# Ten fp32 products into an unread bank, eight before and two after the routing products of the expert layer

**Profile.** The page is one execution under the profiler, slowest core; times in us unless marked ns, Lnnn a source line. Parts: engine busy times, 40 slices in busy tenths (PEclk is TensorE's granted clock), DMA queues, the critical chain, the costliest instruction groups (busy, mean ns, idle before and its releaser), DMA issues.

```text
span 2738.9 us, 50257 instructions
## 1 busy us (share of the span) xinstructions
PE 2640.5 (96%) x20220; PEld 2166.7 (79%) x20220; DVE 1429.8 (52%) x2681; ACT 998.4 (36%) x1563; POOL 0.2 (0%) x4
## 2 busy tenths in 40 slices
PE   7999999999999999988899999999999999998998
PEld 7986555555555655667899979998889899987998
DVE  5752233233323333367566757666565566665665
ACT  5442122221211221235444565443444444454443
POOL 0000000000000000000000000000000000000000
PEclk9998899999999999999999999999999999999999
DMA  6456799999999999953355424554333255532552
GB/s 252 156 189 260 328 429 429 429 428 429 428 428 428 429 429 428 429 209 107 117 185 184 158 93 155 183 184 152 111 124 124 93 183 181 181 117 93 183 180 98
DMA packets 64248, 665.62 MB, mean 243 GB/s; under 512 B 7136, under 2 KB 7264, under 8 KB 8320
## 3 DMA queue, kind: packets, MB, share of 16 engines
q1 hardware_dynamic: 64128, 663.90, 62.4%
HBM read 662.82 MB, written 1.05 MB: 242 GB/s over the span
## 4 chain that ended last, share of the span: by engine, by line
PE 90%; DVE 6%; ACT 3%; issue 1%; DMA 0%; DVEq 0%; ACTq 0%; SPq 0%
PE bank L2710 17%; PE bank L272 16%; PE bank L273 15%; PE bank L274 15%; PE bank L2728 8%; PE bank L2700 5%; PE bank L2767 2%; DVE w_lo L262 2%; PE bank L2717 2%; ACT w_hi L254 2%; PE bank L1152 1%; PE bank L737 1%; PE bank L757 1%; PE bank L1160 1%; PE bank L1189 1%
## 5 line engine op out<-in xcount | busy, mean ns | idle before, releaser
L262 DVE TENSOR_TENSOR w_lo<-ring,w_hi 128x2048 fp32r<-128x2048 f32 (+1 forms) x244 | 557.4, 2284 | 306.5 <-ACT w_hi L254 306.3
L272 PE MATMUL bank<-ht_hi,w_hi 128*128 128x256 f32 x2112 | 611.2, 289 | 3.5 <-DVE w_lo L262 3.1
L273 PE MATMUL bank<-ht_lo,w_hi 128*128 128x256 f32 x2112 | 598.0, 283 | 0.0
L274 PE MATMUL bank<-ht_hi,w_lo 128*128 128x256 f32 x2112 | 597.9, 283 | 0.0
L254 ACT ACTIVATE w_hi<-ring 128x2048 fp32r<-128x2048 f32 (+1 forms) x244 | 464.2, 1902 | 306.4 <-PE bank L274 289.9
L272 PEld LDWEIGHTS bank<-ht_hi,w_hi 128*128 128x128 f32 x2112 | 405.7, 192 | 15.3 <-issue 8.6
L273 PEld LDWEIGHTS bank<-ht_lo,w_hi 128*128 128x128 f32 x2112 | 405.9, 192 | 3.5 <-issue 3.4
L274 PEld LDWEIGHTS bank<-ht_hi,w_lo 128*128 128x128 f32 x2112 | 405.4, 192 | 0.0
L2710 PE MATMUL bank<-ring,big 128*64 128x256 f32 x2048 | 239.5, 387 | 0.0
L2710 PE MATMUL bank<-moe_w,big 128*64 128x256 f32 x2048 | 235.2, 382 | 0.0
L2899 DVE TENSOR_SCALAR big<-bank,big 128x64 f32<-128x64 f32 x256 | 60.8, 279 | 333.1 <-PE bank L2717 333.1
(11 more groups left out here) (394 smaller groups left out, 4143.4 us busy)
## 6 DMA issues: line engine op xcount, KB each, us to landing
ring<-post SPq DMA_DIRECT2D x213, 1024.0 KB, 4.8
ring<-wgu SPq DMA_DIRECT2D x64, 2048.0 KB, 13.6
moe_w<-wgu SPq DMA_DIRECT2D x64, 2048.0 KB, 15.3
big<-wdn SPq DMA_DIRECT2D x32, 2048.0 KB, 17.5
moe_w<-wdn SPq DMA_DIRECT2D x32, 2048.0 KB, 16.2
ring<-pre SPq DMA_DIRECT2D x28, 1024.0 KB, 4.8
ring<-post SPq DMA_DIRECT2D x3, 768.0 KB, 4.2
con<-consts SPq DMA_DIRECT2D x1, 1427.5 KB, 13.4
```

Source lines behind the costliest of these rows:

```text
L262: dve.tensor_tensor(w_lo[:, u % SR, 0:w], ring[:, u % R, 0:w], f32(w_hi[:, u % SR, 0:w]), ALU.subtract).then_inc(ph.lo, 1)
L272: pe.matmul(out, wh, xh, start=start and k == k0, stop=False, **kw)
L273: pe.matmul(out, wh, xl, start=False, stop=False, **kw)
L274: mm = pe.matmul(out, wl, xh, start=False, stop=stop and k == k1 - 1, **kw)
```

**Timings so far.**

| what | value |
|---|---|
| median of three runs | 2742.55 us |
| profiled execution, its own time | 2740.68 us |
| profiled execution, span | 2738.9 us |
| mean granted TensorE clock | 0.982 |
| PE busy | 2640.5 us (96%) |
| DVE busy | 1429.8 us (52%) |
| share of PE in the chain that ended last | 90% |

**Task.**

```python
def moe_ffn(h, w_router, b_router, w_gate_up, b_gate_up, w_down, b_down):
    ...
    logits = (hf @ w_router).astype(jnp.float32) + b_router.astype(jnp.float32)
    top_v, top_i = lax.top_k(logits, TOP_K)
    top_w = jax.nn.softmax(top_v, axis=-1)
    ...
    def expert_block(args):
        xb, e = args
        gu = xb @ w_gate_up[e] + b_gate_up[e]
        gate = jnp.minimum(gu[:, :D_EXPERT], SWIGLU_LIMIT)
        up = jnp.clip(gu[:, D_EXPERT:], -SWIGLU_LIMIT, SWIGLU_LIMIT)
        glu = gate * jax.nn.sigmoid(SWIGLU_ALPHA * gate)
        return ((up + 1.0) * glu) @ w_down[e] + b_down[e]
```

**Modification.**

`idle_work(n)` issues n products of `ident` (128x128) and a 128x256 block of `hm` into bank 6. Eight are issued ahead of the wait for the chosen experts, two behind the routing products and ahead of the gather. Nothing reads their result: the gather writes bank 6 from its first product on with `start=True`. They wait for nothing and signal nothing.

```diff
@@ def moe_pe(pe):
+            def idle_work(n):
+                for k in range(n):
+                    pe.matmul(bank[6][:, 0:S], ident, hm[:, k % KB, :], start=True, stop=True)
+
+            idle_work(8)
             pe.wait_ge(s_gt, 1)
             pe.matmul(bank[5][:, 0:E], c("before"), chosen[:, 0, :], start=True, stop=True)
...
             mm.then_inc(s_cn, 1)
+            idle_work(2)
 
             def list_places(pe):
```

**After the run.** Change in run time: -0.19%.

| kernel | runs | median, us | lowest to highest, us |
|---|---|---|---|
| before | 12 | 2741.23 | 2739.0 to 2744.49 |
| changed | 12 | 2737.11 | 2731.69 to 2738.36 |

The ratio is 0.9981 with a 95% interval of 0.9972 to 0.9990: 0.19% faster, about 5 us of 2741, with an interval that excludes no change. The medians are 4.1 us apart. The times of the changed kernel lie in two groups, two runs at 2731.7 and ten from 2735.3 to 2738.4; the profiled execution (2738.36 us, span 2736.6 us) is of the upper one. Both groups are undisturbed runs.

The account below looks back on a forecast made before the run. TensorE was taken to bound the kernel; 3.6 us from the gather, 2.5 us from the first group and about 1 us from small products, less 0.3 us, made 6.8 us: 2742.55 to 2735.8 us, range 2731 to 2743.

Parts of the forecast that it names:

- the first gap: TensorE's 3.83 us idle before the first routing product, in which the granted clock falls to half at about 227.3 us.
- The price of a filler and the room for it: Before the first routing product: about 0.45 us per product, 3.6 us for eight, fitting the 3.83 us gap without delay.
- The gain of the full clock: Gather at full clock saves 3.6 us, first gate-and-up group 2.5 us, small products about 1 us less 0.3 us.
- The smallest term: Small routing and turning products save about 1 us, less 0.3 us for the two products before the gather.
- Nothing swallows it in the loop: In the expert loop, the next item's transfers move forward with the first group; no slack swallows the 6.8 us.
- The second fall: In item 0's bias scatter: the clock fall at about 271.6 us stays, since the new products do not touch it.
- A gain of over 0.2%: Whole kernel faster by over 0.2% (5.5 us), chance 0.62; within 0.2%, 0.34; slower by over 0.2%, 0.04.
- The other side: Fill too thin around routing products: clock falls a few us later, extra products add up to 1.5 us, about 2743.5 us.

**Why the prediction was right at the place of the change, and where it missed.**

**The main cause.** The changed kernel is faster because eight products of 256 columns bridge the 3.8 us in which TensorE waits for the choice of experts, and the clock then stays at 2.4 GHz through the gather and the first gate-and-up group. From the router's logits to the end of that group the changed kernel takes 13.44 us, the kernel before 19.87: 6.4 us. That the fill in the first gap causes it is shown from three sides. With the eight products alone the same part takes 13.30 us and the kernel 2735.6 us against 2742.43 for the kernel before (ratio 0.9976, interval 0.9966 to 0.9985). With the two behind the routing products alone it takes 20.97 us and the kernel 2743.47 us against 2740.63. With twice as many fillers of two columns, which keep TensorE busy through the wait, it takes 20.69 us, the clock falls at 228.0 us, and the kernel takes 2743.47 us against 2742.43. The whole times of these last two kernels don't differ from that of the kernel before beyond their intervals (ratios 1.0007 and 1.0005).

**What brings the clock down.** The prediction named the first gap. The kernel before lost its clock at 227.3 us, 2.3 us into that wait. With the two late products alone it was lost at 225.2 us, within 0.1 us of the start of the same wait, after 4.5 us of the router's products of 128, 32 and two columns at 100% busy. So in that execution the wait was not what brought it down, and what TensorE does ahead of the wait counts too; how much each adds was not tried, and neither were fewer than eight fillers. Shown is that eight products of 256 columns in the wait keep the clock.

**The price of a filler and the room for it.** The prediction estimated 0.45 us for a product and 3.6 us for eight in a gap of 3.83 us. Measured: 0.46 us and 3.70 us, with 0.28 us of the gap left, so nothing is put off. Right.

**The gain of the full clock.** The prediction expected 6.8 us: 3.6 in the gather, 2.5 in the first group, 0.7 in the small products after what the two late fillers hold up. Between first routing product and end of the group the timelines give 0.4 us before the gather, 3.5 us from there to the group and 2.5 us in the group: 6.4 us. The smallest term was put too high: 0.4 us where 0.7 was expected. The small products between gather and group give back nothing (0.76 us from the gather's end to the group before, 0.75 us after), as the group then waits for ScalarE's copy of the gathered rows, 0.61 us in the chain. The two late fillers do cost, 0.14 us against the kernel without them, and buy nothing: the 0.7 us gap behind the small routing products did not bring the clock down when it was open.

**Nothing swallows it in the loop.** The prediction said that the transfers move forward with the first group and that the loop has no slack. From the end of item 1's first group to the last additions every kernel with the same expert work takes 896.80 us, to 0.01 us, whether it started early or late. Right.

**The second fall stays, but not its length.** The prediction expected the fall in the bias scatter of item 0 to stay, and it did; it gave it no term in the sum. That is the step that missed by most. This stretch is not fixed: it was 17.1 us in the kernel before, 20.5 us in both profiled executions of the changed kernel, 17.1 us with the eight alone and with the two alone, and 13.7 us with fillers of two columns. The part of the kernel that holds it took 45.03, 46.64, 44.99, 45.04 and 43.48 us. So 1.6 us of the profiled gain went there. Another 1.6 us went into what lies ahead of the change: 0.2 us were there when TensorE's wait near 204.6 us ended, and about 1.4 us follow, where the changed kernel's clock was at half for 3.4 us from 204.4 us on and that of the kernel before was not. 0.9 us lie behind the expert loop, and their cause stays open. 6.4 less these 4.1 leaves the 2.3 us between the two profiled spans. With the eight alone the profiled execution had none of these three losses and its span was 7.8 us shorter than that of the kernel before.

**The size by times.** The medians differ by 4.1 us (12 runs each), by 3.8 us in a second measurement, the means by 5.1 and 5.2 us. The profiled spans differ by less, 2.3 us, because the profiled execution of the kernel before was 0.6 us under its median and that of the changed kernel 1.3 us over its own. The times of the changed kernel form two groups some 5 us apart, near 2732.5 and near 2737.5 us; those of the kernel before spread over 6 us too, from 2738.75 to 2745.03 us. No execution of the changed kernel in the lower group was profiled. The one of the kernel with the eight alone (2732.85 us) lies there, and it differs from the second profiled execution of the changed kernel (2738.56 us) by just these pieces: 1.9 us ahead of the change, 1.7 us in the scatter, 1.9 us behind the loop, and 0.1 us in the stretch that was changed. That such pieces are why 6.4 us at the place of the change show as 4 to 5 us in the whole is read from these few profiles and not shown for the other runs. Whether the upper group comes more often because the first stretch is gone, or by chance, stays open.

**Where luck helped.** The forecast of 2735.8 us was 6.8 us off a median of three runs, 2742.55 us. The median of twelve is 2741.23 us, and 6.8 us off that would have been 2734.4 us. So the forecast of the time came within 1.3 us of the measured 2737.11 us partly because its base was 1.3 us too high. A gain of over 0.2% had been given a chance of 0.62, and the measured one is just inside 0.2%, which had 0.34.

The Trainium skill, page "TensorE: Matmul & The Clock Gate", section "What's actually happening", says that the gate halves the clock by how busy the array has been and that its timer runs freely, so that the place of a transition shifts from run to run. The traces agree on the second point: near 204 us all these kernels have issued the same instructions, and the changed kernel lost its clock there at 204.4 us and the one with the two alone at 204.7 us, while the kernel before and the one with the eight alone kept it. On the first they show that the busy share of the profile's rows is no measure of it: with fillers of two columns that share was 1.00 when the clock fell at 228.0 us.

**The other side.** The prediction's way to no gain was a fill too thin around the small routing products, with the clock falling a few us later and a time of about 2743.5 us. It did not happen with 256 columns. With fillers of two columns the clock did fall, at full occupation, and the kernel took 2743.47 us.

**The second stretch is its own matter.** Item 0's scatter takes 16.1 us in the kernel before. With its bias products left out of that kernel the scatter took 1.93 us, the clock did not fall there and the whole took 2725.01 us, 17.4 us less than with them (that kernel leaves out the down bias). So it would be the larger gain to go for. How much of it a version that still adds the bias would get was not tried.

**What to carry to other kernels.**

Where TensorE waits in front of a chain that it alone bounds, look at the granted clock behind the wait, not only at the idle time: here the work behind a wait of 3.8 us, which itself followed 4.5 us of small products, took 6.4 us longer at half clock. Eight products of 256 columns, which wait for nothing, write a bank that is overwritten anyway and are done when the wait ends, bought that back here; sixteen of two columns, which kept the queue just as occupied, didn't. Read a gain of some us at one place from marks in the trace as well as from the medians, since other slow stretches move by as much from one execution to the next.

**What was not expected of the hardware.**

- TensorE at 100% busy, with products of two columns and a weight load for each, lost its full clock at 228.0 us, and so did the bias scatter of item 0, at 100% busy with products of 32 and 64 rows one after another. The same scatter without the 32-row products, 1.93 us long, did not.
- In the second stretch the clock stayed at half for 13.7 to 20.5 us although TensorE was busy all the time. In both stretches and in every kernel profiled it came back only within the gate-and-up group, never during the gather of 64 columns or in the bias scatter. The short stretch of 3.4 us in the changed kernel, from 204.4 us on, ended under products of 256 columns.
- At full clock the gather of item 0 (two pieces, 1.89 and 1.98 us) did not bring the clock down, behind a gap of 0.69 us either.
